# A norm's squares added in pairs on VectorE, and first products, decay transposes and filling matmuls reordered, in the first stage of a transformer block

### What is the reference?

```python
h = rmsnorm(x, norm1_g)                        # y = x * rsqrt(mean(x*x) + eps) * g
q, k, v, f_logit, u, sv, gates = split(h @ w_in)   # 512, 512, 512, 8, 512, 512, 2048 columns
logf = log_sigmoid(f_logit + b_f)              # decay: cumulative sums of logf enter the logits
y_a = forgetting_attention(q, k, v, logf) @ w_a
y_b = spatial_gating(gelu(u), gelu(sv), ln_v_g, ln_v_b, w_sgu, b_sgu) @ w_b
g_a, g_b = split(gates)
x = x + (sigmoid(g_a) * y_a + sigmoid(g_b) * y_b) @ w_o
x = x + square(relu(rmsnorm(x, norm2_g) @ w_up)) @ w_down
return rmsnorm(x, normf_g)

def spatial_gating(u, v, ln_g, ln_b, w_s, b_s):
    v = layernorm(v, ln_g, ln_b)               # over 512 channels
    # windows of 128 positions, 8 groups: mixed = W_s[g] @ v + b_s, lower block triangle
    return u * mixed
```

### What does the change do?

It has three parts. GpSimd makes the first two layer-norm products (blocks 0 and 1) before it waits for the fifth half-chunk load (`d_x[4]`) and issues the loads of `wf` and of the first pair weights; before, these came ahead of the products. In the list, 20 filling matmuls are put behind the first norm, the 36 before the second norm become 48, and the decay transposes `a6` to `a11` move ahead of some projections (`k7`, `k4`, `q0`) and layer-norm blocks. For the third to the eighth chunk VectorE adds the second half of the squares to the first (one operation of 128x2048 bf16), and the norm takes four matmuls on the sums, where it took eight on the squares.

```diff
 STAGE1 = """
-w16 x0.0 x0.1 n0 s0 s1 s2 s3 r0 c0 x1.0 x1.1 c1 c2 w36 n1 u0 x2.0 u1 x2.1 u2 u3 s4 c3 bias n2 s5 m0 x3.0 s6 x3.1 f1 s7
...
-x7.0 x7.1 c6 s9 s10 f4 f6 n7 c7 u10 k6 v5 f5 q4 u11 f7 z s11 u12 cum r2 u13 off v7 c8 c9 s12 s13 m6 u14 a0 c10 a1 c11
-s14 s15 r3 a2 m7 v6 a3 k0 a4 a5 m8 c12 k1 a6 k7 a7 m9 k4 a8 a9 c13 q0 c14 a10 a11 c15 m10 m11 u15 k2 m12 m13 k5 score
-q6 m14 m15
+w16 x0.0 x0.1 n0 w20 s0 s1 s2 s3 r0 c0 x1.0 x1.1 c1 c2 w48 n1 u0 x2.0 u1 x2.1 u2 u3 s4 c3 bias n2 s5 m0 x3.0 s6 x3.1
...
+u9 m5 x7.0 x7.1 c6 s9 s10 f4 f6 n7 c7 u10 k6 v5 f5 q4 u11 f7 z s11 u12 cum r2 u13 off v7 c8 c9 s12 s13 m6 u14 a0 c10
+a1 c11 s14 s15 r3 a2 m7 v6 a3 k0 a4 a5 m8 k1 a6 a7 k7 a8 a9 c12 m9 a10 a11 k4 c13 q0 c14 c15 m10 m11 u15 k2 m12 m13 k5
+score q6 m14 m15
 """
...
             def norm1(pos):
                 w.wait_ge(a_ln, pos)
+                if pos >= 2:
+                    w.wait_ge(v_sa, pos - 1)
+                    for kc in range(4):
+                        ins = e.matmul(ps(0), onesb[:], sq[:, kc * 512:(kc + 1) * 512], start=kc == 0, stop=kc == 3)
+                    ins.then_inc(p_norm, 1)
+                    return
                 for kc in range(8):
...
@@ VectorE's walk of the list
-                if kind == "n":
+                if kind == "sq" and item[1] >= 2 and item[2] == 1:
+                    w.wait_ge(a_sq, 2 * item[1] + 4)
+                    e.tensor_tensor(sq[:, 0:2048], sq[:, 0:2048], sq[:, 2048:4096], ALU.add).then_inc(v_sa, 1)
+                elif kind == "n":
                     for kc in range(8):
                         h_piece(item[1], kc)
...
@@ GpSimd
             load(wsTb[:], wsT_d[:, :], d_wsTb)
-            w.wait_ge(d_x[4], 16)
-            load(wf[:], wf_d[:, :], d_wf)
-            load(Wp[0][0][:], wpair_d[0, 0], d_Wp[0][0])
-            load(Wp[0][1][:], wpair_d[0, 1], d_Wp[0][1])
-            w.wait_ge(d_wsTb, 16)
-            e.memset(wsTb[64:128, :].rearrange("p (g i) -> p g i", i=128)[:, :, 0:64], 0.0).then_inc(g_ws, 1)
-            w.wait_ge(g_ws, 1)
...
                     e.tensor_tensor(vln_of(blk)[:], vtmp[blk % 2][:], lng[:], ALU.mult).then_inc(g_vln, 1)
                     if blk == 1:
+                        w.wait_ge(d_x[4], 16)
+                        load(wf[:], wf_d[:, :], d_wf)
+                        load(Wp[0][0][:], wpair_d[0, 0], d_Wp[0][0])
+                        load(Wp[0][1][:], wpair_d[0, 1], d_Wp[0][1])
+                        w.wait_ge(d_wsTb, 16)
+                        w.wait_ge(g_vln, 2)
+                        e.memset(wsTb[64:128, :].rearrange("p (g i) -> p g i", i=128)[:, :, 0:64], 0.0).then_inc(g_ws, 1)
+                        w.wait_ge(g_ws, 1)
                         load(Wp[0][2][:], wpair_d[0, 2], d_Wp[0][2])
```

More of the change, by code:

```diff
@@ L59 @@
 STAGE1 = """
-w16 x0.0 x0.1 n0 s0 s1 s2 s3 r0 c0 x1.0 x1.1 c1 c2 w36 n1 u0 x2.0 u1 x2.1 u2 u3 s4 c3 bias n2 s5 m0 x3.0 s6 x3.1 f1 s7
-u4 n3 m1 x4.0 u5 u6 x4.1 f0 v0 u7 r1 v2 f2 n4 x5.0 m2 x5.1 v3 v1 c4 f3 n5 x6.0 x6.1 c5 m3 q1 k3 v4 n6 s8 m4 u8 u9 m5
-x7.0 x7.1 c6 s9 s10 f4 f6 n7 c7 u10 k6 v5 f5 q4 u11 f7 z s11 u12 cum r2 u13 off v7 c8 c9 s12 s13 m6 u14 a0 c10 a1 c11
-s14 s15 r3 a2 m7 v6 a3 k0 a4 a5 m8 c12 k1 a6 k7 a7 m9 k4 a8 a9 c13 q0 c14 a10 a11 c15 m10 m11 u15 k2 m12 m13 k5 score
-q6 m14 m15
+w16 x0.0 x0.1 n0 w20 s0 s1 s2 s3 r0 c0 x1.0 x1.1 c1 c2 w48 n1 u0 x2.0 u1 x2.1 u2 u3 s4 c3 bias n2 s5 m0 x3.0 s6 x3.1
+f1 s7 u4 n3 m1 x4.0 u5 u6 x4.1 f0 v0 u7 r1 v2 f2 n4 x5.0 m2 x5.1 v3 v1 c4 f3 n5 x6.0 x6.1 c5 m3 q1 k3 v4 n6 s8 m4 u8
+u9 m5 x7.0 x7.1 c6 s9 s10 f4 f6 n7 c7 u10 k6 v5 f5 q4 u11 f7 z s11 u12 cum r2 u13 off v7 c8 c9 s12 s13 m6 u14 a0 c10
+a1 c11 s14 s15 r3 a2 m7 v6 a3 k0 a4 a5 m8 k1 a6 a7 k7 a8 a9 c12 m9 a10 a11 k4 c13 q0 c14 c15 m10 m11 u15 k2 m12 m13 k5
+score q6 m14 m15
 """
@@ L332, in build @@
             sem("a_" + n) for n in ("sq", "ln", "rs", "unit", "et", "sp", "lnv", "rsv", "vt", "stg", "e", "sig", "sq2", "ln2", "rs2", "rl")]
-        v_eps, v_const, v_one, v_h, v_z, v_w, v_tot, v_x, v_cs, v_hl, v_ms, v_aq, v_stg, v_bs, v_st, v_mv, v_tv, v_nm, v_sm, v_uv, v_fill, v_rc, v_y, v_ya, v_m1, v_x1, v_h2, v_dn, v_o = [
-            sem("v_" + n) for n in ("eps", "const", "one", "h", "z", "w", "tot", "x", "cs", "hl", "ms", "aq", "stg", "bs", "st", "mv", "tv", "nm", "sm", "uv", "fill", "rc", "y", "ya", "m1", "x1", "h2", "dn", "o")]
+        v_sa, v_eps, v_const, v_one, v_h, v_z, v_w, v_tot, v_x, v_cs, v_hl, v_ms, v_aq, v_stg, v_bs, v_st, v_mv, v_tv, v_nm, v_sm, v_uv, v_fill, v_rc, v_y, v_ya, v_m1, v_x1, v_h2, v_dn, v_o = [
+            sem("v_" + n) for n in ("sa", "eps", "const", "one", "h", "z", "w", "tot", "x", "cs", "hl", "ms", "aq", "stg", "bs", "st", "mv", "tv", "nm", "sm", "uv", "fill", "rc", "y", "ya", "m1", "x1", "h2", "dn", "o")]
         g_zero, g_one, g_ws, g_ms, g_ak, g_tri, g_vln, g_mg, g_a = [sem("g_" + n) for n in ("zero", "one", "ws", "ms", "ak", "tri", "vln", "mg", "a")]
```

### Where does the old version spend its time?

The page is one execution under the profiler, slowest core; times in us unless marked ns, Lnnn a source line. Parts: engine busy times, 40 slices in busy tenths (PEclk is TensorE's granted clock), DMA queues, the critical chain, the costliest instruction groups (busy, mean ns, idle before and its releaser), DMA issues.

```text
span 1163.2 us, 22599 instructions; the slowest of 8 cores (1158.2 to 1163.2 us)
## 1 busy us (share of the span) xinstructions
PE 1115.3 (96%) x8122; PEld 581.0 (50%) x8256; DVE 468.2 (40%) x741; ACT 561.3 (48%) x743; POOL 278.5 (24%) x371
## 2 busy tenths in 40 slices
PE   6799989999999999999999999999999999999996
PEld 2265546666666665544444444444444444444442
DVE  2378653333333322152222466333444443331335
ACT  3688678888888889942222332111111111113332
POOL 1114323021011021052222003333333333333220
PEclk8899999999999999999999999999999999999998
DMA  7956021010010040075000834111111222130113
GB/s 191 219 194 150 2 43 31 2 34 3 1 35 2 2 71 13 2 125 121 1 1 1 191 109 73 37 37 37 37 37 37 37 37 41 33 57 17 73 73 145
DMA packets 19947, 68.35 MB, mean 59 GB/s; under 512 B 3056, under 2 KB 3216, under 8 KB 15632
## 3 DMA queue, kind: packets, MB, share of 16 engines
q0 software_dynamic: 6736, 31.51, 15.5%
q1 hardware_dynamic: 12816, 35.36, 9.6%
q10 hardware_dynamic: 288, 0.03, 0.0%
HBM read 89.27 MB, written 8.98 MB: 84 GB/s over the span
## 4 chain that ended last, share of the span: by engine, by line
PE 86%; DMA 5%; DVE 3%; issue 2%; ACT 2%; POOL 1%; SPq 0%; DVEq 0%; ACTq 0%; POOLq 0%
PE pss L670 19%; PE pss L689 19%; PE pss L461 10%; PE pss L361 6%; PE pss L523 5%; PE pss L654 5%; PE pss L358 4%; PE pss L620 4%; PE pss L615 4%; PE pss L579 2%; PE pss L574 2%; PE pss L547 2%; DMA xbuf<-xprev 2%; DMA xbuf<-xown 1%; PE pss L377 1%
## 5 line engine op out<-in xcount | busy, mean ns | idle before, releaser
L1090 DVE TENSOR_TENSOR x1T<-pss,x1T 128x512 f32<-128x512 f32 x224 | 154.2, 691 | 263.0 <-PE pss L689 244.0
L768 ACT ACTIVATE PT<-pss 128x1024 bf16<-128x1024 f32 x224 | 225.0, 1023 | 37.6 <-PE pss L461 25.6
L689 PE MATMUL pss<-aT,fdn 128*128 128x512 bf16 x1003 | 224.5, 379 | 1.9 <-DVE x1T L1090 0.8
L670 PE MATMUL pss<-h2T,fup 128*128 128x512 bf16 x1003 | 224.5, 379 | 1.1
L862 ACT ACTIVATE rl<-pss 128x512 f32<-128x512 f32 x128 | 76.4, 597 | 306.7 <-PE pss L670 305.2
L1214 POOL TENSOR_TENSOR aT<-rl 128x512 bf16<-128x512 f32 x128 | 133.9, 1046 | 261.1 <-ACT rl L862 261.1
L689 PEld LDWEIGHTS pss<-aT,fdn 128*128 128x128 bf16 x1024 | 100.0, 98 | 121.9 <-issue 1.2
L670 PEld LDWEIGHTS pss<-h2T,fup 128*128 128x128 bf16 x1024 | 100.2, 98 | 120.8
L523 PEld LDWEIGHTS pss<-V,PT 128*128 128x128 bf16 x2176 | 107.2, 97 | 62.8 <-issue 4.2
L523 PE MATMUL pss<-V,PT 128*128 128x65 bf16 x2176 | 118.3, 193 | 2.5 <-POOL PT L1162 1.6
L1162 POOL TENSOR_SCALAR_AFFINE_SELECT PT<-PT 128x128 bf16<-128x128 bf16 x128 | 37.3, 296 | 275.7 <-ACT PT L768 244.5
(11 more groups left out here) (152 smaller groups left out, 1170.8 us busy)
## 6 DMA issues: line engine op xcount, KB each, us to landing
xbuf<-xprev SPq DMA_DIRECT2D x8, 1024.0 KB, 7.4
xres<-xown SPq DMA_DIRECT2D x32, 256.0 KB, 5.2
fup<-w_up POOLq DMA_DIRECT2D x8, 1024.0 KB, 8.6
fdn<-w_down POOLq DMA_DIRECT2D x8, 1024.0 KB, 8.8
out<-ostg SPq DMA_DIRECT2D x32, 256.0 KB, 2.0
xbuf<-xown SPq DMA_DIRECT2D x6, 1024.0 KB, 6.6
Wb<-wmrg POOLq DMA_DIRECT2D x8, 768.0 KB, 13.6
Wp<-wpair POOLq DMA_DIRECT2D x12, 256.0 KB, 5.3
```

The costliest lines, as they stand in the source:

```text
L670: ins = e.matmul(ps(fc), fup[e8 % 2][:, kc * 512 + fc * 128:kc * 512 + (fc + 1) * 128], h2T[:, kc * T + I * 512:kc * T + (I + 1) * 512], s ...
L689: ins = e.matmul(ps(4 + dc % 4), fdn[e8 % 2][:, fc * 1024 + dc * 128:fc * 1024 + (dc + 1) * 128], aT[n % 4][:, fc * 512:(fc + 1) * 512], s ...
L768: e.activation(out=PT[k % 4][:, :], in_=ps(sb, 2), func=AF.Exp, scale=0.125).then_inc(a_e, 1)
L1090: e.tensor_tensor(xsl(dc, I), ps(4 + dc % 4), xsl(dc, I), ALU.add).then_inc(v_dn, 1)
```

### How long did it take before?

| what | value |
|---|---|
| median time of the kernel before | 1165.34 us |
| the profiled execution, its own time | 1164.83 us |
| its span on the slowest core (core 4) | 1163.2 us |
| spans of the eight cores | 1158.2 to 1163.2 us |
| busy over the span: PE, PEld, DVE, ACT, POOL | 96%, 50%, 40%, 48%, 24% |
| chain that ended last, by engine | PE 86%, DMA 5%, DVE 3%, issue 2%, ACT 2%, POOL 1% |
| TensorE busy in the first six slices of 40 (29 us each), in tenths | 6 7 9 9 9 8 |
| ScalarE busy in the same slices | 3 6 8 8 6 7 |
| VectorE busy in the same slices | 2 3 7 8 6 5 |

### What did the forecast say?

In the first 165 us, load waits and engine chains bound until about 56 us, then nearly full TensorE and ScalarE, plus two transfers near 108 and 165 us. Gains 5 + 1 + 2 = 8 us, less 1: 1158 us, range 1151 to 1166.

### Faster or slower?

New time over old: 1.0099, so slower.

The change made the kernel slightly slower. In the first measurement it took 1181.16 us (median) beside 1166.15 us for the kernel before, a ratio of 1.0099 (95% interval 1.007 to 1.0128); measured again it took 1170.02 us beside 1166.74 us, a ratio of 1.0026 (1.0015 to 1.0037). The first figure is the higher one because in two of the three executions behind its ratio cores 2 and 3 had a mean granted TensorE clock of 0.965 to 0.968 (the other six 0.985 or more) and took some 13 us longer, while the second ratio comes from seven of nine executions, with medians of 1169.56 us beside 1166.63 us, in which no core had this. What follows reckons with these two medians: the change cost 2.9 us. Forecast were 1158 us, a gain of 7.

A forecast was written before the change was run, and what follows sets the result against it.

The forecast's parts named there:

- GpSimd's first products ahead of the load wait, with the filling matmuls: Early layer norms: ScalarE's 7.28 us wait goes, about 7 us, plus up to 1 us from fills; 5 us kept.
- The filling matmuls: Behind the first norm, mostly in an idle 4.85 us: next 8.61 us of matmuls start at faster clock, up to 1 us.
- the decay transposes moved up: Before the first scores: decay rows' transfer (3.61 us) starts some 3 us earlier, scores no longer wait, about 2 us gained.
- Halving six norms: Norms of eight matmuls, 2.00 us each: TensorE saves at most 6 us, VectorE adds sums; 1 to 2 us gained.
- One microsecond off for new waits: Deduction from the summed gain of 8 us: 1 us for new waits, giving 1158 us.
- The way to the other side that was named: Six sums of 2.8 us ahead of buffer-freeing products; last load later by up to 17 less 7 us: 1172 us.
- the chances: Whole kernel: faster by over 2% 0.02, within 2% 0.97, slower by over 2% 0.01.
- One reading: Bound of the stage: TensorE and ScalarE nearly full from 60 to 160 us.

### Why was the prediction wrong?

The prediction was 1158 us, 0.6% faster; the kernel became 0.3% slower (1169.56 us against 1166.63, ratio 1.0026, interval 1.0015 to 1.0037). The main cause is one part of the change: **VectorE's sums of the squares stand behind the products of the chunk before in VectorE's order, and the norms now wait for them** (TensorE for 15.1 us in four of six norms, on core 4). Put alone on the kernel before, the sums cost 12.0 us (1178.74 us beside 1166.79, ratio 1.0101); the change without them took 1158.24 us (ratio 0.9922), a gain of 8.6 us. Moved to an earlier place in VectorE's order, three of the six sums gave back 5.8 us (1163.75 us) with the same work.

Point by point:

- **GpSimd's first products ahead of the load wait, with the filling matmuls: 8 us at most, of which 5 were kept.** Right in mechanism and about right in size. ScalarE's wait of 7.28 us for GpSimd is gone, and this part alone took the kernel from 1166.63 to 1160.43 us, 6.2 us.
- **The filling matmuls: up to 1 us of these; the decay transposes moved up: 2 us more.** Right as far as it can be told. Without the sums the change took 1158.24 us and GpSimd's part alone 1160.43 us, which leaves 2.2 us for both. The first projections end 0.9 us earlier with the fills (26.79 us instead of 27.67), and the fills put back as before cost about 1 us, within the uncertainty. The first scores' wait of 2.2 us for the decay rows' transfer is gone once the transposes are moved; its issue lies 6.85 us ahead of them instead of 4.06, the 3 us that were forecast.
- **Halving six norms: 1 to 2 us gained, counted as 1.** This step failed, in its sign and by about 13 us: a loss of 12.0 us. It took the cost from the sum's duration, at most 2.8 us, half of it if bf16 runs faster. The duration was no problem: 1.21 to 1.23 us, below the good end of that bound. (The Trainium skill, "VectorE: DVE Perf Modes", section "The perf-mode tier table (the rule you actually need)", gives 1224 ns for a bf16 addition of 2048 elements in SBUF; the trace agrees.) It did say that a norm whose squares came last would be delayed, but it took that delay for the sum's own time. What was missing is the place in the order. VectorE takes its instructions one after the other, and the sum of a chunk stands behind eight products (5.39 us) and often a mixing (1.8 us) of earlier chunks. The squares of the sixth chunk were ready at 84.97 us and their sum began at 88.58 us. (The Trainium skill, "TensorE: Matmul & The Clock Gate", section "Architectural detail: the array is 16× 32×32, not 1× 128×128", says that VectorE's queue is strictly first in, first out; this row agrees.)
- **The new order closed a loop, which the prediction didn't see.** Before, a norm went from ScalarE's squares to TensorE to ScalarE's Ln and Exp, and didn't need VectorE until its products. With the sum, the products of a chunk wait for its norm, the norm for its sum, and the sum for the products of the chunk before. One turn of it, from the trace: products and mixing from 81.47 to 88.58 us, the sum to 89.79, the norm's matmuls from 90.31 to about 91.8, Ln and Exp to 93.36, next products at 93.46: 11.99 us where it is 7.10 us without the sums. From the third chunk's products to the eighth's, where five of the six sums lie, it takes 64.82 us on core 4 instead of 51.37.
- **One microsecond off for new waits.** TensorE's waits for the sums came to 15.1 us on core 4 between 36 and 125 us, and the granted clock from 60 to 100 us fell from 1.00 to 0.83, as TensorE came back from its idle times at the lower of its two levels. Three of a norm's four matmuls took 1.49 us after such a wait and 0.81 us without one.
- **The way to the other side that was named: sums of 2.8 us each fill VectorE and delay the last load, 1172 us.** The right part was suspected for the wrong reason, and that this figure lies near the measured time is luck. VectorE wasn't filled: from 60 to 100 us it was busy 28.01 us of 40, less than before (30.90), and ScalarE waited at most 0.4 us for input loads where it had waited 3.2 us. Nor do the terms given lead there: 17 less 7 us on 1165 us make 1175 us, and 1172 only if the other 3 us of gain are taken off as well. The range ended at 1166 us and left this way out.

That the kernel stayed within 2% of before, as the chances said, owes much to a gain of 8.6 us and a loss of 12.0 us that nearly cancel. One reading was too wide: ScalarE was nearly full from 60 to 100 us (38.07 us of 40), but not from 100 to 160 us (44.5 us of 60 on core 4 before); no term rested on it.

Not settled: why two cores ran for a long stretch at a granted clock of 0.81 in the profiled execution of the first measurement. An execution with the fills of before had a pair of cores at the same low mean clock (0.960 and 0.962), and seven of nine further executions of the change had no such core, so it is not counted as an effect of the change.

### What carries over to other kernels?

Before you move work from a full engine to one with idle time, look at what stands ahead of it in that engine's order at the moment when its result is wanted: an engine that runs a step behind, off the critical path, can put that whole step on the path once somebody waits for it. Here halving six norms of 2.00 us, at most 6 us of matmuls saved, ended in a loss of 12.0 us. Ask whether the new dependency closes a loop between iterations (this chunk's norm, the chunk before's products), and if a change bundles several parts, cost each by itself: a gain of 8.6 us and a loss of 12.0 us looked like a change of 0.3%.

### What was not expected of the hardware?

In the first profiled execution of the change a pair of cores ran at a granted clock of 0.81, neither of TensorE's two levels, while the other six ran at full clock (1.00 from 140 to 160 us): cores 2 and 3 had it in the 20 us slices from 120 to 200 us and were back at 1.00 from 220 us on, with TensorE busy nearly all of both times.

```profile
140.00:150.00 10.00, 9.91 (x69) 5.15 (x68) 8.20 (x16) 5.33 (x10) 6.50 (x5) 0.81 0.01 2
150.00:160.00 10.00, 9.72 (x86) 5.79 (x86) 4.19 (x10) 5.94 (x11) 2.54 (x2) 0.81 0.00 0
```

These are two windows of core 2 (window in us and its length, then PE, PEld, DVE, ACT and POOL busy with counts, granted clock, DMA share, GB/s); core 4 has 1.00 in both.
